# Whole units of a projection, in place of half units, between the pieces of attention in TensorE's order

**Trace summary.** One profiled execution on the slowest core, in us unless ns is written; L12 is line 12 of the kernel. 1 busy time (PEld: TensorE's weight loads), 2 busy tenths in 40 slices (PEclk: granted clock), 3 DMA queues, 4 the chain that ended last, 5 costly groups with the idle time before them and its releaser, 6 DMA issues.

```text
span 3779.5 us, 37434 instructions
## 1 busy us (share of the span) xinstructions
PE 3331.3 (88%) x14196; PEld 2516.5 (67%) x14196; DVE 1942.0 (51%) x2802; ACT 1259.3 (33%) x2074; POOL 396.4 (10%) x315
## 2 busy tenths in 40 slices
PE   7867899997985799998799979899979977979997
PEld 6634688875744368887566676677856647757876
DVE  5455654345536554445566554644457655464434
ACT  4411432233332243233334433322233333332222
POOL 2021000012002110001200120200021003020001
PEclk9876799998976689999899999999989989999998
DMA  3200023222210012222211231222211102212222
GB/s 136 67 2 0 23 95 100 94 78 73 89 45 2 1 48 95 97 99 78 66 51 51 68 100 56 73 95 90 94 63 56 56 34 95 73 58 93 95 95 73
DMA packets 73289, 260.25 MB, mean 69 GB/s; under 512 B 8233, under 2 KB 10413, under 8 KB 72617
## 3 DMA queue, kind: packets, MB, share of 16 engines
q1 hardware_dynamic: 72152, 253.78, 20.1%
q0 software_dynamic: 976, 4.33, 0.4%
HBM read 255.98 MB, written 2.10 MB: 68 GB/s over the span
## 4 chain that ended last, share of the span: by engine, by line
PE 55%; issue 28%; DVE 8%; POOLq 3%; ACT 2%; DVEq 2%; POOL 1%; DMA 0%; ACTq 0%; SPq 0%
PE bank L464 39%; POOLq L2055 3%; PE bank L521 2%; PE bank L750 2%; PE bank L509 1%; PE bank L555 1%; PE bank L761 1%; DVE w_lo L1385 1%; DVEq L1695 1%; PE bank L626 1%; PE bank L615 1%; PE bank L549 1%; DVE h_d L1679 1%; PE bank L771 1%; PE bank L775 1%
## 5 line engine op out<-in xcount | busy, mean ns | idle before, releaser
L464 PE MATMUL bank<-a_hi,w_hi 128*128 128x512 f32 x2064 | 837.5, 406 | 114.9 <-DVE a_lo L1410 50.3
L1385 DVE TENSOR_TENSOR w_lo<-w_raw,w_hi 128x1024 fp32r<-128x1024 f32 (+2 forms) x488 | 623.8, 1279 | 410.0 <-ACT w_hi L918 408.1
L464 PE MATMUL bank<-a_hi,w_lo 128*128 128x512 f32 x2064 | 813.0, 394 | 0.0
L464 PE MATMUL bank<-a_lo,w_hi 128*128 128x512 f32 x2064 | 812.8, 394 | 0.0
L464 PE MATMUL bank<-b_hi,w_hi 128*128 128x512 f32 (+1 forms) x1712 | 663.1, 387 | 95.0 <-DVE w_lo L1385 56.4
L464 PE MATMUL bank<-b_lo,w_hi 128*128 128x512 f32 (+1 forms) x1712 | 655.6, 383 | 0.0
L464 PE MATMUL bank<-b_hi,w_lo 128*128 128x512 f32 (+1 forms) x1712 | 654.8, 382 | 0.0
L918 ACT ACTIVATE w_hi<-w_raw 128x1024 fp32r<-128x1024 f32 (+2 forms) x488 | 497.8, 1021 | 445.4 <-DMA w_raw<-weights 445.0
L464 PEld LDWEIGHTS bank<-a_hi,w_hi 128*128 128x128 f32 x2064 | 393.5, 191 | 230.3 <-DVE w_lo L1385 65.4
L464 PEld LDWEIGHTS bank<-a_lo,w_hi 128*128 128x128 f32 x2064 | 394.1, 191 | 86.1 <-issue 7.5
L464 PEld LDWEIGHTS bank<-b_hi,w_hi 128*128 128x128 f32 x1712 | 335.0, 196 | 173.0 <-issue 56.2
(11 more groups left out here) (243 smaller groups left out, 3275.0 us busy)
## 6 DMA issues: line engine op xcount, KB each, us to landing
w_raw<-weights SPq DMA_DIRECT2D x456, 512.0 KB, 3.2
w_raw<-weights SPq DMA_DIRECT2D x16, 384.0 KB, 3.0
x<-x SPq DMA_DIRECT2D x1, 2048.0 KB, 9.6
w_raw<-weights SPq DMA_DIRECT2D x16, 128.0 KB, 2.2
mem<-mem POOLq DMA_DIRECT2D x2, 1024.0 KB, 5.2
out<-x SPq DMA_DIRECT2D x8, 256.0 KB, 2.0
mem<-mem SPq DMA_DIRECT2D x1, 1024.0 KB, 15.4
ple<-ple POOLq DMA_DIRECT2D x2, 512.0 KB, 3.6
```

The costliest lines, as they stand in the source:

```text
L464: last = mm(bank[G_BANK[u % 4] if at is None else at][:, 0:cols], w[:, u % SLOTS, ks], t[:, k, 0:cols], start=(k == 0 and n == 0), stop=(k ...
L1385: tt(w_lo[:, u % SLOTS, w], w_raw[:, u % SLOTS, w], f32(w_hi[:, u % SLOTS, w]), ALU.subtract).then_inc(w_lo_ready, 1)
```

**Old kernel.**

| | before |
|---|---|
| Time, median of three runs | 3777.32 us |
| Profiled execution, its own time | 3781.33 us |
| Its span | 3779.5 us |
| TensorE matmuls busy | 3331.3 us, 88% |
| VectorE busy | 1942.0 us, 51% |
| ScalarE busy | 1259.3 us, 33% |
| TensorE busy, 1924 to 2120 us (`fused`, layer 0) | 194.70 of 196.00 us, granted clock 1.00 |

**Reference program.**

```python
# layer 0 of the second block: 16 heads of 64, three dilated windows
q, k, v = split(u @ a_w_in, 3); q, k = rope(q), rope(k)
for window, dil in ((128, 1), (512, 4), (2048, 16)):
    o, lse = banded_attention(...)
y = combine(outs, lses) @ a_w_out
# layer 1: differential attention, 8 heads with two components of 64
q, k, v = split(u @ b_w_in, 3); q, k = rope(q), rope(k)
p = softmax(q_c k_c^T / 8)            # for c = 0, 1
a = p[0] - lam * p[1]
y = (rms_norm(a @ v, sub_g) * (1 - lam_init)) @ b_w_out
```

**Change tried.** It touches only the order in TensorE's program, inside the loop over pairs. `half(0)` and `half(1)` are the two halves of one unit (12 matmuls each); after the change nothing stands between them. The second half of the first unit moves from after `outputs` to before `score(r - 1, 0)`; that of the second moves from before `score(r - 1, 3)` to before `score(r - 1, 2)`; that of the third moves from after `turn(r - 1, 3)` to before `rotate(r, 1)`. The matmuls, their operands, banks and waits stay the same, and so do the programs of the other engines.

```diff
--- before.py
+++ after.py
@@ -803,29 +803,27 @@
                     more = r < PAIRS
                     if more:
                         half(0)
+                        half(1)
                     score(r - 1, 0)
                     if r >= 2:
                         outputs(r - 2)
-                    if more:
-                        half(1)
                     score(r - 1, 1)
                     turn(r - 1, 0)
                     if more:
                         half(0)
+                        half(1)
                     score(r - 1, 2)
                     turn(r - 1, 1)
                     if more:
                         rotate(r, 0)
-                        half(1)
                     score(r - 1, 3)
                     turn(r - 1, 2)
                     values(r - 1)
                     if more:
                         half(0)
+                        half(1)
                         rotate(r, 1)
                     turn(r - 1, 3)
-                    if more:
-                        half(1)
                 outputs(PAIRS - 1)
                 if l == 1:
                     meet()
```

**Outcome.** Run time went up by 0.75%.

The changed kernel takes 3803.66 us (median of five runs, 3799.02 to 3815.55), against 3777.26 us for the kernel before (median of five, 3772.07 to 3780.9): 26.4 us more. The ratio is 1.0075, with a 95% interval of 1.0055 to 1.0096.

A forecast was written before the change was run, and what follows sets the result against it. TensorE, busy 170.00 of 170.00 us, was taken to bound the kernel where the change acts. Stalls of 26 us less 10 us saved made it about 16 us slower: 3792 us, between 3780 and 3803 us.

The forecast's parts named there:

- the wait between score 2 and score 3: Score 3 stalls 1.3 us and turn 2 another 0.5 us: about 1.9 us per pair in layer 1, 1.1 in layer 0.
- The filling of the gap: Work left between score 2 and score 3 in layer 1: score 1.1 us, turn 0.4 us, rotation 0.5 us.
- the gain from two breaks saved: Joining halves removes two breaks per pair; with the restart, 0.5 to 0.9 us per pair, some 10 us over 14 pairs.
- the restart after the outputs: Part of the saving per pair, counted with about 0.2 us for two joined halves to reach 0.5 to 0.9 us.
- The first pair: Between score 0 and score 1 of each layer's first pair, which has no outputs: about 2.6 us lost.
- the outputs cover this wait: Between score 0 and score 1 in other pairs, the outputs' 3.1 us with the score's 1.1 us are just enough.
- 26 us of stalls: Stalls on TensorE's path: 7 x 1.9 for layer 1, 7 x 1.1 for layer 0, 2 x 2.6 for first pairs.
- The way to the other side: Breaks cost about 1.3 us per pair, score 3 and turn 2 stall only 1 us: about 3778 us; within 0.2% chance 0.2.

**Why the prediction was right in its direction and short in its size.**

The forecast was 3792 us (3780 to 3803), slower by about 15 us; the measured median was 3803.66 us, 26.4 us slower and just above the range. The direction and the main mechanism held; the sum was too small because its gain was sized too large and two losses were missing from it. That it came within 12 us is partly luck: a gain about 8 us too large and some 10 us of missing losses stood against stalls that were sized some 7.5 us too large.

- **Main cause: the wait between score 2 and score 3.** The forecast said that once the half unit leaves this place, score 3 stalls on the exponentials and the next turn on its normalisation. That is what happens: with this one move alone the kernel took 3794.35 us, 14.8 us more than before, and the two stretches of attention that hold the change (in each layer from the first rotation to the last score) grew by 15.0 us, of the 27.0 us by which the full change lengthens them. With half of another unit put into the same place, the first two units still whole, the pairs in the middle of a layer were no longer than before (30.39 and 28.71 us, against 30.63 and 28.76) and the kernel took 3785.66 us. `score` writes one pair of PSUM banks, so a score can't start before the last one's exponentials have read them; from score to score that took 3.4 us in this gap in both layers (3.45 and 3.39 us), though the work listed in it differs.
- **Its size.** 1.9 us per pair were forecast for layer 1 and 1.1 us for layer 0. A middle pair of the changed kernel is 1.49 us (30.20 less 28.71) and 0.67 us (31.07 less 30.39) longer than in the kernel with the gap filled. The filling of the gap was read too small: score, turn and rotation were added up as 2.0 us for layer 1, but 5.27 us with half a unit, less the 2.72 us by which that half lengthens the program, leave 2.55 us. In sum 15 us in place of 21.
- **The step that failed: the gain from two breaks saved, "0.5 to 0.9 us per pair, some 10 us over 14 pairs".** With only the first unit joined, which saves one break, a middle pair became 0.23 us shorter in layer 0 (30.39 against 30.63) and 0.05 us in layer 1 (28.71 against 28.76). The second break gave nothing that shows: with only the second unit joined, a middle pair of layer 1 grew by 1.48 us, and its two new waits are 1.39 us (0.81 and 0.58). That is under 2 us in all. The forecast compared 2.94 us for a half, from its first matmul to the start of the next piece, with 5.66 us for a whole unit, and added to the difference an estimate for the restart after the outputs. In that kernel the half that left the place between score 0 and score 1 freed 2.76 us in layer 1 (7.45 to 4.69) and 2.95 us in layer 0 (7.59 to 4.64), and where it joined another half it cost 2.72 us in both (11.62 to 14.34 and 12.49 to 15.21 us from score 3 to the next score 0); a whole unit is then 5.44 us. In layer 1 nearly all of the rest belongs to the seam between the neighbours and stays when the half leaves. The Trainium skill, in "TensorE: Matmul & The Clock Gate", section "Step-by-step: what each phase is for", says that the drain of one matmul overlaps the fill of the next. The 0.05 us of layer 1 agree with it; the 0.23 us of layer 0 are a small cost of a break that did come back.
- **Missing: the last pair of each layer.** It has no projection beside it. Before, a turn and half a unit stood between the rotation of k and that pair's score 0; now only the turn does, and score 0 waits 2.21 us in layer 0 and 2.65 us in layer 1 for VectorE to finish the rotation. With only the third unit joined the two stretches grew by 4.8 us, all of it in the last pairs; the whole kernel took 3781.57 us against 3779.60, no difference beyond the noise.
- **Missing: matmuls at half rate after a wait.** In layer 1's first pair score 1 to score 2 took 9.33 us in the change, and 7.71 us in the kernel with the gap filled, which has the same waits there but the full clock; in layer 0's last pair score 0 to score 1 took 6.29 us against 4.65; in layer 1's seventh pair score 3 to the next score 0 took 14.18 us, where a middle pair's 14.99 less the absent unit (5.44), with the wait of 2.65 and 0.35 us more of waiting in the turn (0.94 against 0.59 us), make 12.55. That is 1.6 us each, together 4.9 us. The three stretches of 3.4 us at half the clock begin just where these matmuls become slow, and the kernel before had none between a layer's first and last score. This is the smaller part of the loss: the middle pairs lost their time at the full clock. Why the clock fell at these places, and not behind the waits of the middle pairs, no run shows.
- **The first pair.** 2.6 us per layer were forecast for the missing outputs. With only the first unit joined the stretches grew by 0.4 us in layer 0 and 3.2 us in layer 1; without the half-rate matmuls (1.6 us) and before the small gain of the other pairs (1.7 us) the two first pairs lost about 3.7 us, where 5.2 were forecast. In layer 0 score 1 follows score 0 there after 3.57 us in place of 4.02, though 2.72 us of work have left: 2.3 us of wait, of which the half moved ahead of score 0 wins back 0.4 us, since score 0 had waited there. In all other pairs the outputs cover this wait, as forecast; they were read as 3.1 us, their row shows 3.70.

So the measured sum is 15.0 us for the gap, 4.8 us for the last pairs, 3.6 us for the first unit (1.6 of them at half rate), and 3.6 us more, 3.3 of them at half rate, that none of the three showed alone: 27.0 us. Against the forecast's 26 us of stalls less 10 us, the gain is the largest single error. The way to the other side that the forecast named, breaks dear enough to pay for the stalls, did not occur.

The Trainium skill, in "Perfetto Trace Analysis", section "Optimization Strategy", reads a gap that repeats on the engine that should be saturated as a possible lack of SBUF or PSUM for the next tile. This trace agrees in so far as the repeated wait of 0.81 us before score 3 is for two banks that have yet to be read. A second pair of score banks was not tried.

**What to carry to other kernels.**

Where one in-order engine interleaves two streams, the pieces of one are the cover for the latency of the other: list every gap between dependent pieces, set the latency (3.4 us here) against what the program holds in that gap, and look at the first and the last round separately, since they lack some of the cover. Price a moved piece by the difference that its presence makes to a period, not from its own first start to the start of what follows.

**What the runs showed of the hardware.**

The same program can take several us more or less outside the part that was changed. Between the two attention stretches, from score 3 of layer 0's last pair to the first rotation of layer 1, six kernels ran the same program. The time was 715.6 us in the kernel before, 711.0 in the changed one, 712.8, 712.9 and 720.9 with only the first, only the third or only the second unit joined, and 716.0 in the changed kernel with half a unit put back between score 2 and score 3. Time at half the clock, summed from the trace over this stretch, was largest (89 us) in the longest of these and smallest (61 us) in the shortest. A comparison of two profiled executions is therefore better made stage by stage: by whole executions the change cost 17.7 us, by its own stretches 27.0 us, and by the medians 26.4 us.
